# The last feed-forward block with one plain double in place of two, and all four token mixes beside it

**Profile.** One profiled execution on the slowest core, in us unless ns is written; L12 is line 12 of the kernel. 1 busy time (PEld: TensorE's weight loads), 2 busy tenths in 40 slices (PEclk: granted clock), 3 DMA queues, 4 the chain that ended last, 5 costly groups with the idle time before them and its releaser, 6 DMA issues.

```text
span 2155.3 us, 30597 instructions
## 1 busy us (share of the span) xinstructions
PE 2140.4 (99%) x12718; PEld 1899.4 (88%) x12718; DVE 1561.7 (72%) x1798; ACT 891.9 (41%) x1110; POOL 166.0 (8%) x135
## 2 busy tenths in 40 slices
PE   9999999999999999999999999999999999999998
PEld 7998998888777888998998898998788888998997
DVE  8975976453466548984898897697788768874983
ACT  6532533242233425541445543344572356442443
POOL 0000003610123100000000000000102002000002
PEclk9999999999999999999999999999999999999999
DMA  4332332232222223332242233233222123332231
GB/s 162 108 128 69 108 118 98 98 118 95 81 79 78 80 88 116 108 128 78 99 134 84 79 106 127 79 99 108 88 69 69 50 86 111 99 127 79 98 132 45
DMA packets 59176, 210.39 MB, mean 98 GB/s; under 512 B 6560, under 2 KB 8992, under 8 KB 58784
## 3 DMA queue, kind: packets, MB, share of 16 engines
q1 hardware_dynamic: 58464, 205.30, 28.3%
q0 software_dynamic: 288, 2.62, 0.3%
q10 hardware_dynamic: 288, 0.52, 0.1%
HBM read 206.33 MB, written 2.10 MB: 97 GB/s over the span
## 4 chain that ended last, share of the span: by engine, by line
PE 94%; DVE 4%; ACT 1%; issue 1%; DMA 0%; SPq 0%; DVEq 0%; ACTq 0%
PE accs L672 25%; PE accs L673 25%; PE accs L674 25%; PE mixbs L674 3%; PE mixbs L673 3%; PE mixbs L672 3%; PE mixbs L1240 1%; PE mixbs L1217 1%; DVE w_lo L1834 1%; PE accs L1179 1%; PE accs L1178 1%; PE accs L1177 1%; ACT w_hi L1301 0%; PE mixbs L1059 0%; DVE rstd L1969 0%
## 5 line engine op out<-in xcount | busy, mean ns | idle before, releaser
L1301 ACT ACTIVATE w_hi<-w_raw 128x1024 fp32r<-128x1024 f32 x497 | 515.4, 1054 | 600.6 <-PE accs L674 281.9
L1834 DVE TENSOR_TENSOR w_lo<-w_raw,w_hi 128x1024 fp32r<-128x1024 f32 x497 | 613.7, 1238 | 108.9 <-ACT w_hi L1301 102.6
L672 PE MATMUL accs<-x_hi,w_hi 128*128 128x512 f32 (+1 forms) x1408 | 490.7, 349 | 2.1 <-DVE x_lo L1901 1.8
L674 PE MATMUL accs<-x_hi,w_lo 128*128 128x512 f32 (+1 forms) x1408 | 484.0, 344 | 0.0
L673 PE MATMUL accs<-x_lo,w_hi 128*128 128x512 f32 (+1 forms) x1408 | 483.8, 344 | 0.0
L672 PEld LDWEIGHTS accs<-x_hi,w_hi 128*128 128x128 f32 x1408 | 267.0, 190 | 35.6 <-DVE x_lo L1901 3.1
L674 PEld LDWEIGHTS accs<-x_hi,w_lo 128*128 128x128 f32 x1408 | 266.9, 190 | 32.0
L673 PEld LDWEIGHTS accs<-x_lo,w_hi 128*128 128x128 f32 x1408 | 267.2, 190 | 29.9
L672 PE MATMUL accs<-hid_hi,w_hi 128*128 128x512 f32 (+1 forms) x714 | 275.8, 386 | 0.0
L673 PE MATMUL accs<-hid_lo,w_hi 128*128 128x512 f32 (+1 forms) x714 | 275.7, 386 | 0.0
L674 PE MATMUL accs<-hid_hi,w_lo 128*128 128x512 f32 (+1 forms) x714 | 275.6, 386 | 0.0
(11 more groups left out here) (408 smaller groups left out, 3086.5 us busy)
## 6 DMA issues: line engine op xcount, KB each, us to landing
w_raw<-weights SPq DMA_DIRECT2D x383, 512.0 KB, 3.2
y_t<-h SPq DMA_DIRECT2D x16, 128.0 KB, 1.9
h<-x_t SPq DMA_DIRECT2D x3, 512.0 KB, 6.4
k1c<-const POOLq DMA_DIRECT2D x1, 1536.0 KB, 7.7
k2c<-const POOLq DMA_DIRECT2D x1, 1024.0 KB, 7.7
h<-x_t ACTq DMA_DIRECT2D x2, 256.0 KB, 4.0
w_raw<-weights SPq DMA_DIRECT2D x1, 384.0 KB, 4.8
cst<-const SPq DMA_DIRECT2D x1, 161.0 KB, 7.8
```

Of the source, the lines that this page charges most:

```text
L672: pe.matmul(bank, w_hi[:, n % HI_SLOTS, w], hi, start=start, stop=False, skip_group_check=read_between)
L674: return pe.matmul(bank, w_lo[LO[n]][:, w], hi, start=False, stop=stop, skip_group_check=read_between)
L1301: act.activation(w_hi[:, n % HI_SLOTS, :], w_raw[RAW[n]][:, :], ACT.Copy).then_inc(hi_split, 1)
L1834: dve.tensor_tensor(w_lo[LO[n]][:, :], w_raw[RAW[n]][:, :], w_hi[:, n % HI_SLOTS, :].bitcast(F32), ALU.subtract).then_inc(lo_split, 1)
```

**Starting point.**

| what | value |
|---|---|
| three runs, median (lowest to highest) | 2157.51 us (2157.3 to 2158.07) |
| the profiled execution's own time | 2157.14 us |
| its span, one core, mean granted TensorE clock | 2155.3 us, 0.998 |
| TensorE (PE) busy | 2140.4 us, 99% |
| VectorE (DVE) busy | 1561.7 us, 72% |
| ScalarE (ACT) busy | 891.9 us, 41% |
| chain that ended last | PE 94%, DVE 4%, ACT 1% |
| longest single wait of PE in the whole span | 2.0 us |
| PE waits between 1770 and 1900 us | none listed |
| 1810.1 to 1832.0 us: PE busy, DVE busy | 21.90 of 21.90 us, 21.02 of 21.90 us |
| starts of 512-column matmuls in a plain double | 0.2267 us apart (1797.42 to 1800.82 us, 15 steps) |
| one weight sum on DVE (L1823), one split (L1834) | 1219 ns, 1238 ns mean |

**Task.**

```python
def swiglu_ffn_2(x, w_in, w_out):
    gate, up = jnp.split(x @ w_in, 2, axis=-1)      # d_ff = 2816 = 22 tiles of 128
    return (jax.nn.silu(gate) * up) @ w_out

h = h + 0.5 * swiglu_ffn_2(rmsnorm_2(h, ffn2_norm[layer]), ffn2_w_in[layer], ffn2_w_out[layer])
```

**Change tried.** In part 3 the second hidden double is made by the seven products too. The new `plain_last` on ScalarE and on VectorE finishes the norm and mixes all four pairs beside the one plain double that is left. TensorE's code is as it was. The four blocks of the weights of that double become four parts that are summed on the chip, so seven products are made from the same bytes.

```diff
@@ -48,7 +48,7 @@
 TILES = 8
 
 
-NPLAIN = (2, 1, 1, 2)
+NPLAIN = (2, 1, 1, 1)
 
 PRE = ((), (0, 1, 2), (0, 1, 2), ())
 PHASES = [("ffn0_in0", 42 - 3 * NPLAIN[0]), ("ffn0_out0", 12), ("ffn0_in1", 35), ("ffn0_out1", 10), ("pool_in", 4), ("v", 4), ("pool_in2", 4),
@@ -1448,13 +1448,31 @@
                 silu_plain(d, 1)
                 split(n0 + 5)
 
+            def plain_last(f, d, n0, a):
+
+                r = FFN_NORM[f]
+                round_norm(r)
+                split(n0 + 2)
+                split(n0 + 3)
+                round_mixed(f, 0)
+                split(n0 + 4)
+                take_root(f"norm{r}", 1.0 / D, rstd[:, :])
+                round_mixed(f, 1)
+                act.wait_ge(drained, a + 1)
+                silu_plain(d, 0)
+                round_mixed(f, 2)
+                act.wait_ge(drained, a + 3)
+                silu_plain(d, 1)
+                split(n0 + 5)
+                round_mixed(f, 3)
+
             def ffn(f):
                 after = [1, 3, 4, 6][f]
                 for p in range(2):
                     for i, (d, n0, plain) in enumerate(doubles(f, p)):
                         a = OUT0[f"ffn{f}_in{p}"] + 4 * i
                         if plain:
-                            (plain_next if i else plain_first if NPLAIN[f] == 2 else plain_only)(f, d, n0, a)
+                            (plain_next if i else (plain_first, plain_only, plain_only, plain_last)[f])(f, d, n0, a)
                             continue
                         if i == (0 if p else NPLAIN[f]):
                             split(n0 + P2)
@@ -2079,13 +2097,35 @@
                 prepare(n0 + 5)
                 up_plain(d, n0 + 3, a, 1)
 
+            def plain_last(f, d, n0, a):
+
+                r = FFN_NORM[f]
+                mix_tokens(f, 0)
+                rest_norm(r)
+                prepare(n0 + 2)
+                mix_tokens(f, 1)
+                prepare(n0 + 3)
+                mix_tokens(f, 2)
+                prepare(n0 + 4)
+                invert_root(f"norm{r}", rstd[:, :])
+                gate_plain(d, n0, a, 0)
+                mixed_rest(f, 0)
+                up_plain(d, n0 + 1, a, 0)
+                mix_tokens(f, 3)
+                gate_plain(d, n0 + 2, a, 1)
+                mixed_rest(f, 1)
+                prepare(n0 + 5)
+                mixed_rest(f, 2)
+                up_plain(d, n0 + 3, a, 1)
+                mixed_rest(f, 3)
+
             def ffn(f):
                 after = [1, 3, 4, 6][f]
                 for p in range(2):
                     for i, (d, n0, plain) in enumerate(doubles(f, p)):
                         a = OUT0[f"ffn{f}_in{p}"] + 4 * i
                         if plain:
-                            (plain_next if i else plain_first if NPLAIN[f] == 2 else plain_only)(f, d, n0, a)
+                            (plain_next if i else (plain_first, plain_only, plain_only, plain_last)[f])(f, d, n0, a)
                             continue
 
                         before(n0 + P2)
```

**Outcome.** Change in run time: +0.27%.

| kernel | median of the runs (lowest to highest) | ratio to before, 95% interval |
|---|---|---|
| before | 2157.59 us (2157.13 to 2158.07) | |
| changed | 2163.15 us (2162.94 to 2164.22) | 1.0027 [1.0018, 1.0037] |

The changed kernel is slower by 5.56 us. Its profiled execution took 2164.21 us, with a span of 2162.4 us, 7.07 us more than the one of before (2157.14 us). 0.80 us of these had already come before the change acts: the same copy in the mixer starts at 1702.83 us in the trace of before and at 1703.63 us after, and the first `f_s` copy of the whole span is as far apart (56.3 and 57.1 us). From that copy to the `f_s` copy of the last seven-product double it is 368.64 us before (2071.47 less 1702.83) and 374.62 us after (2078.25 less 1703.63), so this trace shows a loss of 5.98 us between the two points.

A forecast was written before the change was run, and what follows sets the result against it. TensorE, busy 99% of the span, was taken to bound the kernel. Waits of 5.8 us less 1.6 us gained gave +4.2 us, with semaphore delays about +4.5 us: 2162.0 us, range 2159.8 to 2164.5.

The forecast's parts named there:

- The gain: TensorE, last feed-forward part: a plain double of 21.8 us becomes a seven-product double of 20.16 us, saving at most 1.6 us.
- The drains: VectorE beside the one plain double: first up tile drained near 1821.1 us, last near 1828.1 us; TensorE waits 1.0 and 4.1 us.
- The waits after that: TensorE, after the last drain: second product waits 0.2 us for the fourth pair, third about 0.5 us for its weight split.
- the second product: TensorE, second of the seven products: waits 4.1 us for the drain and 0.2 us for the fourth pair, summed at full speed.
- side case: TensorE's clock falling in the 4 us wait would make the kernel worse, about 2164 us.

**Why the prediction was right, and which term was too small.**

The cause of the loss is that VectorE's work for a norm, four token mixes and two sums of weights does not fit beside one plain double. TensorE stood for 1.06 us and 3.83 us behind VectorE's drains (its reading of the plain double's finished tiles out of TensorE's accumulators), and with the second wait the granted clock fell to half, which made the following product take 5.19 us instead of 2.88 us. Against that the change brought 1.6 us. The kernel went from 2157.59 to 2163.15 us (2162.0 had been predicted, range 2159.8 to 2164.5). The forecast drew its border between slower and same at 0.2%, with chances of 0.55 and 0.44; the measured rise is 0.27%, with an interval from 0.18 to 0.37%, so it lies close to that border.

- The gain: "1.6 us go away, and that is the most". A seven-product double still takes 20.16 us after the change. With two of the four mixes left out, and TensorE's work as in the changed kernel, the time was 2156.59 us against 2157.39 us, about this gain less the 0.7 us gap that was left. So the seven products in that place cost nothing extra that shows.
- The drains: VectorE's added work was summed one operation after the other, which gave 1821.1 us for the first up tile's drain, 1828.1 us for the last and 1829.3 us for the fourth pair. Less the 0.8 us by which the trace of after was late before part 3 began, they came at 1821.1, 1828.1 and 1829.4 us. The waits of 1.0 and 4.1 us were 1.06 and 3.83 us.
- The waits after that, 0.2 us for the fourth pair and 0.5 us for the third product's weights, did not show: TensorE was slow by then, and both were ready in time. With TensorE kept busy through the long wait they came back, read from the starts: 0.07 us for the fourth pair (1829.57 to 1829.76 us) and 0.37 us for the weights (1831.54 to 1832.03 us).
- The term that was too small is the second product. It stood in the sum at full speed, and the fall of the clock only as a side case at 2164 us. In the profiled execution that side case came true: the granted clock was 0.50 over the product, which took 2.31 us more than at full speed. With 30 matmuls put into the wait, whose output nobody read, the clock stayed at 1.00 and the kernel took 2162.2 us; its trace was 1.55 us shorter from a copy in the mixer to the last seven-product double. So the clock is worth some 1.5 us of the loss net, because half speed also hides the later waits; the rest is the waits themselves. That the number came within 1.2 us is in part luck: the 2.31 us that the sum lacked stand against 0.7 us of later waits that it had and that did not show.
- The amount of VectorE's work, and not this order of it: with the last drain put ahead on VectorE the kernel took 2163.02 us, since the wait, though shorter (2.05 us), only moved to the next of VectorE's results, and the clock fell too. With 2.80 us of another VectorE operation taken away, a reciprocal, and the mixes untouched, it took 2159.55 us, against 2157.39 us of before in the same sitting. Other orders were not tried.

What a full repair would be stays open. Mixing three pairs ahead of the block, between the output tiles of the mixer, took 2166.93 us: it made the block's input tiles late, with TensorE waits of 2.48, 2.73 and 1.21 us at its start, and left one wait of 1.06 us behind the plain double. Other places for the mixes were not tried.

**What to carry to other kernels.**

Work that is dropped from the bottleneck engine may have been the cover under which another engine caught up. Before, VectorE finished the plain double 3.3 us after TensorE had left it, and no wait showed, because the next plain double came to that output tile only with its fourth block, 16.3 us in (72 matmuls, 0.2267 us apart). So ask of each such stage when its last result lands and who needs it first after the change; a sum of the feeding engine's operations, in order, gave these times to 0.1 us. And where that sum leaves TensorE with a wait of some microseconds, count the work behind the wait at the lower clock too: here the fall came with waits of 2.05, 2.37 and 3.83 us.

**What the runs showed of the hardware.**

TensorE's granted clock fell to 0.50 (1.2 of 2.4 GHz) with single waits of 2.05, 2.37 and 3.83 us, each in one profiled execution, and not with waits of 1.06 and 0.57 us. TensorE had been busy before each of the three, but for a wait of 1.0 us some 3 us earlier in the first and the last of them. Where three pairs were mixed ahead, it had been busy too, stood for 2.48 us, and the clock was 0.99 over the next 0.6 us and 0.50 behind them. The clock stayed low for 24 matmuls (5.2 us) after the 3.83 us wait, for 28 (6.7 us, a wait of 0.24 us among them) after the one of 2.05 us, and for 14 (3.1 us) after the one of 2.37 us. So a longer wait did not mean a longer slow stretch.

At the lower level matmuls of 256 columns started 0.213 us apart, at the higher one 0.120 us, each with a weight load of its own. The Trainium skill, "TensorE: Matmul & The Clock Gate", section "Wait — 56ns, not 53.3ns?", gives N ÷ 1.2 GHz between the starts of matmuls of N columns at the lower level, and N ÷ 2.4 GHz and about 2.5 ns at the higher one. For 256 columns that is, as an estimate from that page, 0.213 and 0.109 us. The traces agree with the first; for the second the measured 0.120 us decides.

A reciprocal on VectorE took 3.35 us over 128x512, five times as long as a 128x512 multiply at 0.69 us, and 0.55 us over 128x64. It was VectorE's longest single operation beside the plain double.
